# Rows of the last expert block: gathered from memory, or selected by a product on TensorE

## The edit

VectorE builds, for the last block (block 7, position RUNS - 1), a matrix with the weight of each token at its row (`pick_rows`); TensorE turns it, ScalarE copies it out of PSUM as `pickT`. The gathers' indices of those rows are put out of bounds, their weights are taken out of `wc1` and `wc2`, and GpSimd waits for the stores of the 12 blocks before only. The last block is not stored; its gated rows are multiplied with `pickT`, and VectorE adds the products from PSUM. The first step of the last block's up product comes before the down product of block 11, the other seven after it. In layer 0 the attention's gate is copied out by ScalarE instead of VectorE, the eight filler products `busy(8, 5)` ahead of the next norm's transposes are gone, and the first projection waits for the third finished tile. If routing fills more blocks, the old way is taken (`keep` is 0).

```diff
+                ts_(keep, cumi[:, NE - 1:NE], SURE + 0.5, None, ALU.is_le)
+                ts_(inlast, blk, float(BLOCK_AT[RUNS - 1] * P), None, ALU.is_equal)
+                ts_(inlast, inlast, keep[:, 0:1], None, ALU.mult)
+                stt(slf, inlast, float(NB * P), slf, ALU.mult, ALU.add)
+                dve.drain()
+                dve.tensor_copy(sloti, slf)
...
+                def pick_rows():
+                    dve.wait_ge(sem(f"pe_h.{l}"), count(f"pe_h.{l}", RUNS - 3))
+                    for c in range(2):
+                        for tt in range(NT):
+                            dve.tensor_scalar(pick[c][:, tt * P:(tt + 1) * P], iota[:], rowf[:, c, tt:tt + 1],
+                                              wlast[:, c, tt:tt + 1], ALU.is_equal, ALU.mult)
+                    dve.drain()
+                    dve.tensor_tensor(pick[0], pick[0], pick[1], ALU.add).then_inc(sem(f"d_pick.{l}"), 1)
...
                 for i in range(2):
-                    pool.wait_ge(sem(f"y_stored_{i}.{l}"), count(f"y_stored_{i}.{l}", 16 * len(range(i, RUNS, 2))))
+                    pool.wait_ge(sem(f"y_stored_{i}.{l}"), count(f"y_stored_{i}.{l}", 16 * len(range(i, RUNS - 1, 2))))
                 for tt in range(NT):
+                    if tt == NT - 1:
+                        pool.wait_ge(sem(f"pe_h.{l}"), count(f"pe_h.{l}", RUNS))
                     for c in range(2):
                         pool.indirect_dma_start(yg[tt][c], None, y_dram,
...
-                for b in range(1, RUNS):
+                for b in range(1, RUNS - 1):
                     up(b)
                     turn_hidden(b - 1)
-                    if b < RUNS - 1:
-                        turn_rows(b + 1)
+                    turn_rows(b + 1)
                     down(b - 1)
-
+                turn_hidden(RUNS - 2)
+                pe.wait_ge(sem(f"d_pick.{l}"), count(f"d_pick.{l}", 1))
+                for tt in range(NT):
+                    last = pe.transpose(bank[5][:, tt * P:(tt + 1) * P], pick[0][:, tt * P:(tt + 1) * P], ident[:])
+                last.then_inc(sem(f"pe_pick.{l}"), 1)
+                up_begin(RUNS - 1, 1)
+                down(RUNS - 2)
+                up_part(RUNS - 1, range(1, KD)).then_inc(sem(f"pe_h.{l}"), 1)
                 turn_hidden(RUNS - 1)
+                down(RUNS - 1)
...
+                if l == 0:
+                    gate(2, (2, 3))
+                pe.wait_ge(sem(f"a_pick.{l}"), count(f"a_pick.{l}", 1))
+                pe.wait_ge(sem(f"d_last.{l}"), count(f"d_last.{l}", 1))
+                for tt in range(NT):
+                    if l == 0 and tt == NT - 1:
+                        pe.wait_ge(sem("gate_out.2"), count("gate_out.2", 2))
+                    for hh in range(2):
+                        pe.matmul(scattered_bank(tt, hh)[:], pickT[:, tt, :], yo[(RUNS - 1) % 2][:, hh * 512:(hh + 1) * 512],
+                                  start=True, stop=True).then_inc(sem(f"pe_sc.{l}"), 1)
...
-            gate(2, (0, 1))
-            busy(8, 5)
             turn_tile(2, 0)
             turn_tile(2, 1)
             tile_out(2, 0)
-            pe.wait_ge(sem("d_gate.2"), count("d_gate.2", 2))
+            pe.wait_ge(sem("x_up.2"), count("x_up.2", 3))
...
                     stt(x[:, tt], yg[tt][0], wc1[:, tt:tt + 1], x[:, tt], ALU.mult, ALU.add)
                     dve.drain()
-                    stt(x[:, tt], yg[tt][1], wc2[:, tt:tt + 1], x[:, tt], ALU.mult, ALU.add
-                        ).then_inc(sem(f"x_up.{2 + 2 * l}"), 1)
+                    stt(x[:, tt], yg[tt][1], wc2[:, tt:tt + 1], x[:, tt], ALU.mult, ALU.add)
+                    dve.drain()
                     if l == 0 and tt > 0:
                         scaled(2, tt - 1)
-                    if l == 0 and tt > 1:
-                        tile_out(2, tt - 2)
+                    for hh in range(2):
+                        half = slice(hh * 512, (hh + 1) * 512)
+                        dve.wait_ge(sem(f"pe_sc.{l}"), count(f"pe_sc.{l}", 2 * tt + hh + 1))
+                        last = dve.tensor_tensor(x[:, tt, half], x[:, tt, half], scattered_bank(tt, hh)[:], ALU.add)
+                    last.then_inc(sem(f"x_up.{2 + 2 * l}"), 1)
+                    if l == 0 and tt > 0:
+                        tile_out(2, tt - 1)
```

More of the change, by code:

```diff
@@ L68 @@
 TO_BLOCK = 1.5 * 2 ** 30
-assert NT == 4 and P == 128
+assert NT == 4 and P == 128 and BLOCK_AT[RUNS - 1] == NP - 1
 ADA_SLOT = KD * D
@@ L78 @@
     "n_sq": NT, "n_rs": NT, "n_xn": NT, "n_col": 1, "n_tr": KD, "n_ev0": KD // 2, "n_ev1": KD // 2,
-    "pe_gate": 2, "d_gate": 2, "x_up": NT,
+    "pe_gate": 2, "gate_out": 2, "x_up": NT,
     "xn_stored": 16 * NT, "rt_in": 80, "pe_rt": 1, "d_g": 1, "d_e": 1, "a_r": 2, "d_m": 2, "pe_rank": 1, "d_r": 2 * NT,
     "pe_idx": 1, "d_idx": 1, "over_ids": 1,
+    "d_pick": 1, "pe_pick": 1, "a_pick": 1, "d_last": 1, "pe_sc": 2 * NT,
     "yg_0": 32, "yg_1": 32, "yg_2": 32, "yg_3": 32,
@@ L98 @@
     "pe_o.1": ("pe_cb", G * NT), "d_yo.1": ("d_xdt", G * NT),
+    "d_pick": ("d_v", 1), "pe_pick": ("pe_dt", 1), "a_pick": ("a_dt", 1), "d_last": ("d_a", 1), "pe_sc": ("pe_cs", 2),
     "out_stored": ("first_w", 48), "wq0_in": ("x_in", 16), "wkv0_in": ("sums_stored", 16),
@@ L130, in count @@
             elif use:
-                value = value + (int(use) - (base == "x_up")) * PER_USE[base]
+                value = value + (int(use) - (base == "x_up")) * PER_USE[base] + SECOND_LIFE.get(base, (base, 0))[1]
             return value + (base in CREDIT)
@@ L176, in tile_bank, with scattered_bank @@
             return bank[2 * tt + hh] if i == 1 else bank[4 * (tt % 2) + hh]
+        def scattered_bank(tt, hh):
+            return bank[(4, 6, 0, 2)[tt] + hh]
         def normed_columns(i):
@@ L312, in build @@
         ovi = mv(OVER + 1, dt=I32)
+        keep = mv(1)
+        inlast = mv(2, NT)
+        wlast = mv(2, NT)
+        pickT = mv(NT, P)
+        pick = [hT_flat[:, c * 512:(c + 1) * 512] for c in range(2)]
         low_w2 = work[:, 18944 - EXPERT_SLOT - 2 * D:18944 - EXPERT_SLOT]
@@ L482, in _ @@
                 if g == 0:
-                    for n in range(0, OVER * P, SEQ):
-                        rows = min(SEQ, OVER * P - n)
-                        sp.dma_start(y_dram[NP * P + n:NP * P + n + rows, :], t["x"][0, 0:rows, :]).then_inc(sem("rows_set"), 16)
+                    for n in range(0, (OVER + 1) * P, SEQ):
+                        rows = min(SEQ, (OVER + 1) * P - n)
+                        sp.dma_start(y_dram[(NP - 1) * P + n:(NP - 1) * P + n + rows, :], t["x"][0, 0:rows, :]).then_inc(sem("rows_set"), 16)
             sp.wait_ge(sem("d_late"), 1)
@@ L548, in moe_loads @@
                             load_w2(l, expert_of(b, side), s)
+                sp.wait_ge(sem(f"a_pick.{l}"), count(f"a_pick.{l}", 1))
                 for n in range(RUNS, NB):
@@ L559, in _ @@
             moe_loads(0)
-            sp.wait_ge(sem("d_fin"), 1)
+            sp.wait_ge(sem("d_last.0"), count("d_last.0", 1))
             sp.dma_start(wq[0], dsa_in[:, :, OFF_Q:OFF_Q + 512]).then_inc(sem("wq0_in"), 16)
@@ L703, in moe @@
                 filling = overflow(pool, l)
[L704 to L714, removed]
+                with pool.If(filling > SURE):
+                    for b in range(RUNS, NB):
+                        with pool.If(filling > b - NP):
+                            gather(b)
+                    for b in range(RUNS - 1, NB):
+                        with pool.If(filling > b - NP):
+                            pool.wait_ge(sem(f"y_stored_{b % 2}.{l}"), count(f"y_stored_{b % 2}.{l}", 16 * (b // 2 + 1)))
                 for i in range(2):
-                    pool.wait_ge(sem(f"y_stored_{i}.{l}"), count(f"y_stored_{i}.{l}", 16 * len(range(i, RUNS, 2))))
+                    pool.wait_ge(sem(f"y_stored_{i}.{l}"), count(f"y_stored_{i}.{l}", 16 * len(range(i, RUNS - 1, 2))))
                 for tt in range(NT):
+                    if tt == NT - 1:
+                        pool.wait_ge(sem(f"pe_h.{l}"), count(f"pe_h.{l}", RUNS))
                     for c in range(2):
                         pool.indirect_dma_start(yg[tt][c], None, y_dram,
-                                                bass.IndirectOffsetOnAxis(ap=sloti[:, c, tt:tt + 1], axis=0)
-                                                ).then_inc(sem(f"yg_{tt}.{l}"), 16)
+                                                bass.IndirectOffsetOnAxis(ap=sloti[:, c, tt:tt + 1], axis=0),
+                                                bounds_check=NB * P - 1, oob_is_err=False).then_inc(sem(f"yg_{tt}.{l}"), 16)
                 return filling
@@ L972, in project_beside @@
                     if (b, n) == (0, 0):
-                        pe.wait_ge(sem("d_gate.0"), count("d_gate.0", 2))
+                        pe.wait_ge(sem("gate_out.0"), count("gate_out.0", 2))
                     project(b, n)
@@ L1100, in sides, with up_begin @@
                             for i, s in enumerate(slots_at[n])]
```

(109 more changed lines are left out.)

## The computation

```python
def hierarchical_moe(h, ...):
    ...                                   # group by top-1, two experts inside it
    e_w = jax.nn.softmax(e_val, axis=-1) * g_val
    combine = jnp.sum(jax.nn.one_hot(expert_id, 16) * e_w[..., None], axis=1)
    hid = silu(einsum('td,edf->tef', t, w1)) * einsum('td,edf->tef', t, w3)
    return einsum('tef,efd->td', hid * combine[..., None], w2)

for i in range(2):
    x = x + gate_m * mixer(i, rms_norm(x) * norm_mix[i] * (1 + scale_m) + shift_m)
    x = x + gate_f * hierarchical_moe(rms_norm(x) * norm_ffn[i] * (1 + scale_f) + shift_f, ...)
```

## The kernel as it stood

| what | value |
|---|---|
| median of the runs | 1311.07 us |
| span of the profiled execution | 1306.0 us |
| TensorE busy | 1198.6 us (92%) |
| VectorE busy | 645.8 us (49%) |
| ScalarE busy | 376.4 us (29%) |
| GpSimd busy | 186.8 us (14%) |
| chain that ended last, by engine | PE 75%, DVE 8%, DMA 6%, ACT 3% |

### One profiled run, no edit

How to read it: one execution, slowest core, us unless ns; L and a number is a source line. 1 busy time by engine, 2 the same in 40 slices (tenths; PEclk the granted TensorE clock), 3 DMA queues, 4 the chain that set the end, 5 groups by cost and what they waited for, 6 DMA issues and landing times.

```text
span 1306.0 us, 15084 instructions
## 1 busy us (share of the span) xinstructions
PE 1198.6 (92%) x4919; PEld 640.8 (49%) x4919; DVE 645.8 (49%) x1372; ACT 376.4 (29%) x954; POOL 186.8 (14%) x281
## 2 busy tenths in 40 slices
PE   5999999999999999978999969999889897899991
PEld 3566665656666554444444434433554444444440
DVE  2367668667676653464323243158755425322323
ACT  2144444444444320031222113112265442111210
POOL 1012232323232330001000030101200000100002
PEclk9999999999999999998999988999999999999996
DMA  9941992734724616684999966000390015699976
GB/s 332 323 128 44 356 301 76 241 150 115 249 86 179 244 58 242 262 332 187 415 422 420 391 240 206 0 1 1 70 317 1 1 58 233 267 416 420 421 327 227
DMA packets 102714, 285.94 MB, mean 219 GB/s; under 512 B 18224, under 2 KB 51296, under 8 KB 86384
## 3 DMA queue, kind: packets, MB, share of 16 engines
q1 hardware_dynamic: 82816, 245.65, 50.1%
q10 hardware_dynamic: 13776, 22.57, 5.1%
q0 software_dynamic: 6048, 16.79, 3.5%
HBM read 270.24 MB, written 27.85 MB: 228 GB/s over the span
## 4 chain that ended last, share of the span: by engine, by line
PE 75%; DVE 8%; DMA 6%; ACT 3%; DVEq 3%; issue 2%; SPq 2%; POOL 1%; ACTq 0%; POOLq 0%
PE bank L740 60%; DMA wts<-in_moe_w 2%; PE bank L911 2%; PE bank L1184 2%; DVE work L1742 1%; DMA work<-in_ada_w 1%; ACT xn L1693 1%; PE bank L1089 1%; DMA work<-slot_rows,work 1%; DVE wts L1742 1%; PE bank L1281 1%; PE bank L1051 1%; DVE xn L2295 1%; SPq L455 1%; PE bank L1294 1%
## 5 line engine op out<-in xcount | busy, mean ns | idle before, releaser
L740 PE MATMUL bank<-wts 128*128 128x512 f32 (+1 forms) x1312 | 460.9, 503 | 0.9 <-DVE work L1742 0.5
L740 PE MATMUL bank<-wts,work 128*128 128x512 f32 (+1 forms) x1088 | 377.9, 597 | 14.9 <-DVEq L2131 6.8
L740 PEld LDWEIGHTS bank<-wts 128*128 128x128 f32 x1312 | 244.0, 190 | 178.0 <-issue 162.9
L740 PEld LDWEIGHTS bank<-wts,work 128*128 128x128 f32 (+1 forms) x1088 | 149.0, 167 | 217.8 <-issue 202.3
L1742 DVE SCALAR_TENSOR_TENSOR work<-work,bank 128x256 f32<-128x256 f32 x58 | 24.3, 420 | 183.7 <-ACT work L1582 162.8
L740 PE MATMUL bank<-work 128*64 128x512 f32 (+2 forms) x336 | 105.0, 577 | 6.1 <-DVE work L2100 4.1
L1742 DVE SCALAR_TENSOR_TENSOR work<-work 128x512 f32<-128x512 f32 (+4 forms) x121 | 93.9, 776 | 31.8 <-ACT work L1646 24.5
L1364 ACT ACTIVATE work<-bank 128x512 f32<-128x512 f32 (+2 forms) x120 | 62.8, 538 | 146.9 <-PE bank L740 107.2
L1742 DVE SCALAR_TENSOR_TENSOR wts<-wts,cond 128x1024 f32<-128x1024 f32 x68 | 87.9, 1292 | 4.1
L1582 ACT ACTIVATE work<-bank 128x256 f32<-128x256 f32 x26 | 10.0, 384 | 226.7 <-PE bank L740 226.7
L698 POOL DMA_INDIRECT work<-xn_rows,work x26 | 26.2, 1007 | 261.0 <-PE bank L1089 216.2
(11 more groups left out here) (233 smaller groups left out, 1299.5 us busy)
## 6 DMA issues: line engine op xcount, KB each, us to landing
wts<-in_moe_w SPq DMA_DIRECT2D x90, 1024.0 KB, 22.7
wts<-in_ada_w SPq DMA_DIRECT2D x10, 4096.0 KB, 13.5
work<-in_moe_w SPq DMA_DIRECT2D x24, 1024.0 KB, 23.9
wts<-in_ssd_w_in SPq DMA_DIRECT2D x15, 1024.0 KB, 11.2
slot_rows<-work ACTq DMA_DIRECT2D x26, 512.0 KB, 7.9
xn<-in_moe_w SPq DMA_DIRECT2D x12, 1024.0 KB, 15.6
wts<-in_ssd_w_in SPq DMA_DIRECT2D x16, 512.0 KB, 12.1
work<-running_sums ACTq DMA_DIRECT2D x32, 256.0 KB, 3.7
```

Of the source, the lines that this page charges most:

```text
L740: return pe.matmul(out, lhsT, rhs, start=(k == 0), stop=(k == n - 1))
```

## Timing with the edit

The edit saved 0.51% of the run time.

The changed kernel takes 1303.39 us (median, 1302.98 to 1304.13), beside 1310.81 us before: a ratio of 0.9949, 95% interval 0.9932 to 0.9965, 7.4 us faster. The profiled executions lie 4.8 us apart (1301.2 against 1306.0), because the one of before was among the quickest of its kernel: other executions of it span 1304.8 to 1311.9 us.

What follows compares the result with a forecast made beforehand. It took the end of each expert stage as the bound: gathers about 11 us sooner, then VectorE's walk over four tiles. Gains of about 2.6 and 6 us, summed as 9 us, gave 1302.5 us, range 1298 to 1308.

Steps and rivals of the forecast that it cites:

- the gain would not survive whole: Both layers' ends: gathers start about 11 us sooner, but VectorE's added work leaves 9 us of gain in sum.
- two adds from PSUM: VectorE's merge, per tile: 2 x 0.69 = 1.4 us on top of two weighted sums of together 2.64 us.
- Layer 0, predicted 2.6 us: End of first layer: last tile normalised near 791, where TensorE's transposes of it stood at 793.98; gain about 2.6 us.
- the first pair of gathers land near 764 us: End of first layer: gathers start about 11 us sooner, so their first pair lands near 764 instead of 774.84.
- near 6 us a tile: First layer, VectorE's walk over four tiles from 764: sums, adds, scaling and eviction, with one stall, near 6 us each.
- one stall at the first transposes: First layer, VectorE's walk: one stall for the first transposes, included in near 6 us a tile, without its own size.
- the new wait for the third tile: End of first layer: this wait hides behind VectorE's walk over its four tiles; no size of its own given.
- Layer 1, predicted 6 us: End of second layer: four tiles at 4.1 us end near 1296.5, where the last sums ended at 1302.6; gain 6 us.
- the start of the walk: End of second layer: from weights at 1260.87, 0.9 + 3.7 + 1.4 + 4 (store) + about 9 (gather) gives 1280.
- The warned-of loss: Slower case: adds and TensorE's low-clock restart cost first layer 8 us, second gains only 5: 1314 us; slower 0.04.

## Afterwards

### Why the prediction was right, and where it was off

The prediction was 1302.5 us, 9 us faster than before, 2.6 of them in the first layer and 6 in the second. Measured: 7.4 us faster, 1303.39 us.

**The main cause** is the earlier start of the last gathers, the trips by which the expert rows come back from memory: 754.88 instead of 765.41 us in layer 0 and 1271.82 instead of 1283.14 in layer 1. With the gathers made to wait for the last block again, and all else left as changed, the kernel took 1320.07 us, some 16 us more than with the change and 10 us more than without it. That start has two halves, and the change needs both: with the gathers free of the last block, but its up product put back in one piece ahead of the earlier block's down product, nothing was gained (ratio 1.0002, interval 0.9988 to 1.0015). In the changed kernel VectorE no longer waits for a gather in either layer.

**What gives most of it back** is VectorE. The prediction said that the gain would not survive whole, because every tile pays two adds from PSUM; that was the step that mattered, and it held. With the adds of layer 1 left out the kernel took 1298.30 us, 5 to 6 us less; by the trace they cost four times 1.3 us. VectorE reached the first sums at 1282.38 straight from gating the last block, with no idle time, so the gathers were no longer what it waited for. The Trainium skill, page VectorE: DVE Perf Modes, section Why PSUM operands drop a tier, says that float32 from PSUM is read at the single rate only. The trace doesn't contradict it, but shows no price for it either: the add of 512 elements a row took 0.69 us, and so did one of that size from SBUF (TENSOR_TENSOR wts<-wts, at 736.12). What costs is the time of eight more adds a layer.

**Layer 0, predicted 2.6 us:** with the change in this layer alone 2.6 us were measured (1307.14 against 1309.74 us; ratio 0.9978, interval 0.9966 to 0.9990). The prediction had the first pair of gathers land near 764 us, walked VectorE through four tiles from there and had the last one normalised near 791; the trace has the first sums at 764.01 and that step at 791.48. That both fit is partly luck. VectorE didn't start there because the pair had landed: it came straight from gating the last block (762.88 and 0.68 us more), but for one operation of 0.17 us; that is a step that the prediction didn't time for this layer. And the walk's parts were other ones. It allowed near 6 us a tile and, as what is left of the 27 us, about 3 for one stall at the first transposes. Measured were 6.7 to 7.0 us a tile and 0.36 us for that stall. In the first tile stood a wait that the prediction didn't have, 2.54 us of the first add for TensorE, which paused 2.62 us behind the last down product and then spent 3.47 us on the gate products before it handed out rows. The adds overlap, 1.28 us a pair instead of 1.4, 0.5 us less in all. With the adds of this layer done twice only about half of the added work came out at the end (1305.75 us), so VectorE's walk sets this end only between waits for TensorE.

That the new wait for the third tile would hide was right, but the third tile stands on the path all the same. It was finished at 782.25; ScalarE squares it from 782.29 and only then evicts the first tile (783.70 to 785.19), and TensorE began its first projection at 785.31. From the start of that square to the first projection it was 3.0 us before the change too (784.09 to 787.12). So the first projection came sooner by the 1.8 us that the third tile came sooner, and the last tile's transposes by 1.6.

**Layer 1, predicted 6 us:** with the change there alone 5.3 us were measured (1304.47 us), in the trace of the fully changed kernel 4.5. The mis-sized term is the start of the walk: 1280 predicted, 1282.38 measured. The sum went over the gathers. They were in time; what came late was the gating of the last block, which the prediction set at about the same time without adding it up. Two things delayed it. After the first step of the up product TensorE stood 1.40 us, until more weights had come at 1263.31 (the down product of block 11 stands there). And the last down product took 5.35 us, where it had taken 3.65. The windows of the profile over that product, two of the changed kernel and then one of the kernel with layer 1 alone (stretch, its length, busy time of each engine, then the granted clock, DMA share and GB/s):

```profile
1275.50:1279.00 3.50, 3.44 (x10) 1.07 (x12) 0.00 (x0) 0.01 (x1) 2.69 (x3) 0.63 0.91 294
1279.00:1281.00 2.00, 1.91 (x8) 0.39 (x4) 0.04 (x1) 0.00 (x0) 1.39 (x3) 0.79 0.96 281
```

```profile
1274.00:1277.70 3.70, 3.65 (x16) 1.06 (x16) 0.00 (x0) 0.00 (x0) 2.92 (x3) 1.00 0.96 308
```

The same 16 instructions ran at a granted clock of 0.63, later 0.79, in one execution, mostly the lower level of 1.2 GHz, and at 1.00 in the other, 2.4 GHz throughout, where they took 3.65 us. In both, TensorE had stood 1.44 us before the transposes ahead of this product, since the tanh and the products of the last hidden rows no longer run under another block's down product. The Trainium skill, page TensorE: Matmul & The Clock Gate, Part 1, names these two levels, the half rate as that after idling. The rows agree with two levels, and show that the same order of work can fall on either.

The clock only moved this loss about, though. In the execution with layer 1 alone the sums began sooner, 19.9 us behind the start of the last block's up product instead of 21.6, but TensorE then paused 2.70 us and took 8.75 us instead of 7.10 to hand out the rows, VectorE waited for them, and its last add ended 37.2 us behind that start, against 37.3.

**The warned-of loss** (adds and a restart at the low clock cost the first layer 8 us) didn't come: the low clock was there before the change as well. The first two steps of the projection took 3.56 us before, at a granted clock of 0.54, and 3.44 after, at 0.56, against 2.74 us at 1.00 for the next three.

What stays open: in layer 0 the trace of one execution can't tell 1.6 from 2.6 us of gain, since the gate products alone varied between 2.05 and 3.47 us with the clock; the split between the layers rests on the runs. What the dropped filler products and the gate copied by ScalarE do by themselves, no run separates; both stood in the kernel whose gathers were held back, which lost 10 us, so they don't make the gain.

### What to carry to other kernels

When results leave through memory and come back by gathers, let the gathers go before the last block and bring that block in by a product with a selection matrix; but move the block before it forward too, else the gathers start only 4 to 5 us sooner instead of 10 to 11, which here just paid for the adds. Then count the engine that merges: the gain ends where its own work, in layer 1 VectorE's four times 3.9 us, becomes the chain. A sum along the transfers alone is not enough: add up the other input of the merge as well, since here it set the start of the merge in both layers.

### What the runs showed that was not expected

The gathers in layer 0 also land sooner once they are issued. The rows of DMA issues for 740 to 800 us (issues, then median us to landing), of the changed kernel and of the one with the up product in one piece:

```profile
work<-slot_rows,work POOLq DMA_INDIRECT x8, 6.1
```

```profile
work<-slot_rows,work POOLq DMA_INDIRECT x8, 9.0
```

Before the change it was 8.3 us. The load of the attention's first 2 MB of weights is issued when the last block has been gated (762.38 before, 763.62 after). In the changed kernel seven of the eight gathers were issued ahead of that; before, and with the up product in one piece (load 759.86, first gather 761.19), all eight were issued behind it. With the gathers held back, where all eight follow the load too (764.72, first gather 765.55), it was 9.5 us. At the end of layer 1, where no such load is issued, the four kernels lie within 5.4 to 6.2 us. That the shared transfers cause the longer landing fits all of these, but no run takes the load alone away.
